# A hybrid decoder trunk on eight cores: attention values with values stationary, and a fifth folded slab summed by VectorE

## The chip, the cores and the metric

The kernel runs on all 8 cores of one Trainium2 chip. Each core computes its own 64 of the 512 tokens and reads all weights itself; the cores exchange nothing. The time is the device time of the slowest core in microseconds (us), the median of several runs. The engines are TensorE (PE in the profile, PEld for its weight loads), VectorE (DVE), ScalarE (ACT), GpSimd (POOL) and SyncE (SP), which issues the loads of weights.

## The reference

One layer of a decoder trunk: token mixing by three causal branches, then a convolutional feed-forward part. Both are conditioned by `c` through matrix-vector products, whose rows are folded into 4 + 4 slabs (f0 to f7).

```python
shift, scale, gate = adaln(c, mix_mod_w, mix_mod_b)       # silu(c) @ w + b, in three
h = rmsnorm(x, mix_pre_g) * (1.0 + scale) + shift
proj = h @ w_in                                           # q, k, v, indexer, S5, GLA, gates
y_a = attention of each token over its 128 top-scored keys: softmax(q k^T / 8) v, 8 heads of 64
y_b = s5_mixer(...)                                       # state-space scan, gelu, GLU
y_c = gla_mixer(...)                                      # chunked gated linear attention
merged = sum_i sigmoid(gate_i) * (y_i @ w_branch[i])
x = x + gate * rmsnorm(merged @ w_out, mix_post_g)
shift, scale, gate = adaln(c, ffn_mod_w, ffn_mod_b)
x = x + gate * rmsnorm(conv_ffn(rmsnorm(x, ffn_pre_g) * (1.0 + scale) + shift), ffn_post_g)
```

## The kernel before

Each engine runs one list of instructions written out by hand, in program order, with waits on semaphores. There is no scheduler: the order in the code is the order on the engine, and a wait holds everything behind it.

Weights come as panels of 128 x 2048 float32 (1 MB), issued by SyncE in the order of the list `EARLY` (first half) and then `LATE`. Every panel has a slot: 0 to 3 are the region `ring`, 12 and 13 lie in `r2`, 14 and 15 in `r3`, and late panels also take 4 to 9 (`h_hi`, `h_lo`, `highs`) and 10, 11 (`r1`). SyncE waits before each load until the slot's last panel has been used (`panel_free`), then issues it, and goes on to the next; so one load that waits holds all behind it. Around the change the order is f3, f3, f4, f4, q, q, gkq, gkq, gv, f5, f5, gr, gv, f6, f6, gr, and then the gate slabs gl0, gl1, gl2.

TensorE goes through the slabs in this order. Slab k, slab v (`token_slab`, with the products of f3 and f4 in between: `rows_of(i, half)` multiplies one panel by `c` with four matmuls on 32 columns each, and `folded(i)` sums the four rows). Then S5's output in two halves (`s5_output`), q between them, and the turn of q. Then gkq, whose panels are split into a high part (ScalarE, `top`) and a low part (GpSimd, `low_part`, four pieces), so that three matmuls give one product. Then z for GLA's forget gate, gv, gr. Then a stretch in which attention, GLA and the gate slabs alternate (`filler`), and the three branches (`BRANCHES`), which use oT, then ybT, then yaT.

The slabs in `BY_VECTOR`, f5 and f6, are not multiplied by TensorE: VectorE forms the weighted sum of the rows (`row_sums_of`, lines 1323 and 1325, one scaling and seven multiply-adds for a slab), and TensorE only sums it over partitions (`folded`). VectorE's order is: the top-k of the indexer (lines 1290, 1292), the mask (1304 to 1309), the forget gate's z (1340, 1344), the sum of f5, the scan of the forget gate (1349 to 1357), the sum of f6, GLA's scaled keys, and then attention's masks (1435). The top-k waits in its middle until q's product is there.

Attention, for each head h: TensorE multiplies q and k (`s_use`), VectorE adds the mask and takes the minimum (1435), ScalarE takes the exponential and its row sum (894), TensorE turns the probabilities (`probs_turned`, 2016), ScalarE copies them out (671), and TensorE multiplies them with v (`values`). There the turned probabilities are the stationary operand (128 x 128) and v the moving one (64 columns), into `slow` by token; when all heads are done, VectorE divides by the row sums into `ytok`, and TensorE turns that to yaT (1680), which ScalarE copies to `ys[0]`. The three PSUM banks of `side` go round among scores and turned probabilities, four of `acc` among the rest.

Of the kernel before, what the change touches and what calls it, by code (L numbers as in the profile page):

```python
# [16 lines left out]
P = 128  # L17
# [70 lines left out]
EARLY_SLOTS = {PAN[name] + i: s[i] for names, s in ((("f1", "f2", "f3", "f4", "f5", "f6"), (1, 2)), (("gkq",), (2, 3)),  # L88
# [32 lines left out]
def slot(p):  # L121
# [22 lines left out]
BY_VECTOR = (5, 6)  # L144
# [7 lines left out]
                ("glu", 2), ("oT", 1), ("branch0", 2), ("ybT", 1), ("branch1", 2), ("yaT", 1), ("branch2", 2),  # L152
# [42 lines left out]
def build_program(nc):  # L195
# [19 lines left out]
    with ctx:  # L215
# [91 lines left out]
        probT, ytok, qT = tiles(r_ph[:, 0:1024], 2), r_ph[:, 1024:1536], tiles(r_ph[:, 1536:2048], NB)  # L307
# [26 lines left out]
        merged, merged_h = r_ph[:, 0:512], r_ph[:, 1536:1792]  # L334
# [15 lines left out]
        pv_done = sem("pv_done")  # L350
# [64 lines left out]
        def row_sums(i):  # L415
            return r_ph[:, BW * ((i + 1) % 2):BW * ((i + 1) % 2) + BW]
# [7 lines left out]
        def panel_at(p):  # L424

            region, first = next((r, f) for r, f in ((r3, 14), (r2, 12), (ring, 0)) if slot(p) >= f)
            return region[:, PW * (slot(p) - first):PW * (slot(p) - first) + PW]
# [127 lines left out]
        def _(pool):  # L555
# [73 lines left out]
            for p in LOW_BY_POOL:  # L629
                low_part(pool, p, low_pool)  # L630
# [3 lines left out]
            pool.memset(r3[:, 2048:2560], 0.0).then_inc(g_zero, 1)  # L634
            st.do(pool.memset(keep, 1.0))
            st.settle()
            pool.memset(keep.rearrange("p (c t) -> p c t", c=NC)[:, :, 0:1], 0.0).then_inc(g_zero, 1)
# [29 lines left out]
        def _(act):  # L667
# [143 lines left out]
            rows_copy(4)  # L811
# [3 lines left out]
            folded(4)  # L815
# [20 lines left out]
            act.wait_ge(valid_here, 48)  # L836
            for tt in range(NT):
# [50 lines left out]
            filler = {0: ("kt",), 1: ("gl0",), 3: ("gl1", "gelu"), 4: ("o",), 5: ("gl2", "root"), 6: ("zsig",), 8: ("oT",)}  # L888
            for i in range(HA + 1):
                if i < HA:  # L890
                    side_copied(act, s_use(i))
                    if i >= 2:
                        side_read(act, pt_use(i - 2))
# [1330 lines left out]
```

## Time and profile before

| | us |
|---|---|
| median of 3 runs (411.35 to 413.17) | 411.97 |
| the profiled execution, slowest core | 412.43 |
| its span, first to last instruction (core 7) | 410.7 |
| spans of the eight cores | 406.5 to 410.7 |
| TensorE busy | 383.5 (93%) |
| VectorE busy | 225.4 (55%) |
| ScalarE busy | 155.9 (38%) |
| GpSimd busy | 65.5 (16%) |

The span is what the views below cut up; 1.7 us of the profiled execution's time lie around it. Busy time of matmuls contains their modelled ends, so a busy TensorE is not one at its peak. Loads move 103 MB through SyncE's queue in the span.

### The profile page before, as it was taken

How to read it: one execution, taken by the hardware profiler on the slowest of the kernel's cores; microseconds unless marked ns; L12 is line 12 of the kernel's file. 1: busy time of each engine (PE TensorE's matmuls, PEld its weight loads, DVE VectorE, ACT ScalarE, POOL GpSimd, SP SyncE). 2: the span in 40 equal slices, each digit the busy share in tenths (PEclk: the TensorE clock that was granted, in tenths of full speed). 3: DMA queues.
4: the chain of work that ended last, by engine and by line, in shares of the span. 5: the costliest groups of instructions: out<-in, count | busy, mean ns of one | idle time of the engine just before them, and what ended most of it. 6: DMA issues, size and time to landing. Idle time of an engine off the chain costs nothing.

```text
span 410.7 us, 6831 instructions; the slowest of 8 cores (406.5 to 410.7 us)
## 1 busy us (share of the span) xinstructions
PE 383.5 (93%) x2722; PEld 219.7 (53%) x2722; DVE 225.4 (55%) x584; ACT 155.9 (38%) x291; POOL 65.5 (16%) x94
## 2 busy tenths in 40 slices
PE   0898999999989999998999999999999999999994
PEld 0665676677667675875633553555335333344531
DVE  1579599999999999929903301032222303333731
ACT  4733254532430114471246524653123215433630
POOL 1100324104007014738300000000500000000000
PEclk9899999999989999999999999999999999999999
DMA  8999997209874959352899999999999999999971
GB/s 219 326 325 326 331 337 227 105 2 183 226 227 159 309 179 336 135 211 102 247 270 327 340 341 332 338 309 340 322 338 336 304 330 335 340 341 322 299 283 26
DMA packets 21599, 109.66 MB, mean 267 GB/s; under 512 B 2336, under 2 KB 2480, under 8 KB 13888
## 3 DMA queue, kind: packets, MB, share of 16 engines
q1 hardware_dynamic: 19168, 103.03, 76.2%
q0 software_dynamic: 2256, 6.05, 6.4%
q8 instruction: 21, 0.34, 0.3%
q10 hardware_dynamic: 144, 0.15, 0.1%
q14 instruction: 10, 0.08, 0.1%
HBM read 106.47 MB, written 1.57 MB: 263 GB/s over the span
## 4 chain that ended last, share of the span: by engine, by line
PE 63%; DVE 22%; DMA 5%; ACT 5%; issue 3%; SPq 0%; DVEq 0%; ACTq 0%
PE bank L1552 59%; DVE r_ph L1325 3%; DMA ring<-panels 3%; DMA r<-x 2%; DVE r_tmp L1014 1%; PE bank L2121 1%; DVE r_tmp L1017 1%; DVE r_tmp L1015 1%; DVE r_tmp L1016 1%; DVE r_tmp L1164 1%; DVE work L1195 1%; DVE r L1169 1%; PE bank L1680 1%; DVE r_kv L1137 1%; ACT r_tmp L919 1%
## 5 line engine op out<-in xcount | busy, mean ns | idle before, releaser
L1527 DVE SCALAR_TENSOR_TENSOR r_tmp<-r_u,cols_sb,r_tmp 128x64 f32<-128x64 f32 x88 | 20.8, 281 | 28.8 <-ACT r_tmp L982 27.2
L1552 PE MATMUL bank<-h_hi_r,highs_r 128*128 128x512 f32 x80 | 32.5, 406 | 1.5 <-ACT h_hi_r L671 1.5
L1552 PE MATMUL bank<-ring,r_s 128*32 128x256 f32 (+2 forms) x192 | 30.9, 472 | 1.3 <-DMA ring<-panels 1.3
L1552 PE MATMUL bank<-h_lo_r,highs_r 128*128 128x512 f32 x80 | 31.5, 394 | 0.2
L1552 PE MATMUL bank<-r,r_kv 128*32 128x256 f32 (+2 forms) x256 | 31.1, 449 | 0.6 <-ACT r_kv L671 0.6
L1552 PE MATMUL bank<-highs_r,h_hi_r 128*128 128x512 f32 (+1 forms) x72 | 28.9, 401 | 0.9 <-POOL ring_r L517 0.7
L1552 PE MATMUL bank<-highs_r,h_lo_r 128*128 128x512 f32 (+1 forms) x72 | 28.0, 389 | 0.0
L1552 PE MATMUL bank<-ring_r,h_hi_r 128*128 128x512 f32 (+1 forms) x72 | 27.8, 386 | 0.0
L517 POOL TENSOR_TENSOR ring_r<-ring,highs_r 128x512 fp32r<-128x512 f32 x16 | 22.4, 1430 | 22.6 <-ACT highs_r L671 22.6
L1552 PE MATMUL bank<-h_hi_r,ring_r 128*128 128x512 f32 x64 | 25.1, 392 | 0.2 <-DVE ring_r L1147 0.2
L671 ACT ACTIVATE r_ph<-bank 128x512 f32<-128x512 f32 (+2 forms) x21 | 10.8, 520 | 30.9 <-PE bank L1552 28.3
L1552 PEld LDWEIGHTS bank<-r,r_kv 128*32 128x32 f32 (+2 forms) x256 | 13.2, 123 | 17.4 <-issue 13.6
L1552 PE MATMUL bank<-r_kv,r_ph 128*128 128x64 f32 (+2 forms) x96 | 21.9, 387 | 0.4 <-ACT r_ph L671 0.4
L671 ACT ACTIVATE highs_r<-ring 128x2048 fp32r<-128x2048 f32 (+1 forms) x12 | 17.8, 1482 | 9.6 <-DMA ring<-panels 9.6
L1552 PEld LDWEIGHTS bank<-ring,r_s 128*32 128x32 f32 (+2 forms) x192 | 11.4, 127 | 18.6 <-issue 15.0
L1552 PEld LDWEIGHTS bank<-h_hi_r,highs_r 128*128 128x128 f32 x80 | 15.0, 188 | 9.5 <-issue 6.7
L1552 PE MATMUL bank<-ring,r_kv 128*32 128x256 f32 (+1 forms) x168 | 19.9, 455 | 0.0
L671 ACT ACTIVATE r_kv<-bank 128x512 f32<-128x512 f32 (+1 forms) x16 | 9.2, 581 | 26.5 <-PE bank L1552 25.6
L1552 PEld LDWEIGHTS bank<-highs_r,h_hi_r 128*128 128x128 f32 x72 | 14.0, 194 | 7.6 <-issue 3.4
L1435 DVE CUSTOM_DVE_ANT_0 r_tmp<-bank,mb 128x512 f32<-128x512 f32 x8 | 5.4, 687 | 22.0 <-PE bank L1552 22.0
L1552 PEld LDWEIGHTS bank<-h_lo_r,highs_r 128*128 128x128 f32 x80 | 15.0, 188 | 4.1 <-DVE h_lo_r L1150 0.8
L1552 PEld LDWEIGHTS bank<-r_kv,r_ph 128*128 128x128 f32 (+2 forms) x96 | 12.8, 189 | 7.6 <-issue 5.9
(362 smaller groups left out, 730.4 us busy)
## 6 DMA issues: line engine op xcount, KB each, us to landing
ring<-panels SPq DMA_DIRECT2D x48, 1024.0 KB, 13.4
r<-panels SPq DMA_DIRECT2D x24, 1024.0 KB, 23.8
h_hi<-panels SPq DMA_DIRECT2D x8, 1024.0 KB, 23.3
h_lo<-panels SPq DMA_DIRECT2D x8, 1024.0 KB, 23.5
highs<-panels SPq DMA_DIRECT2D x8, 1024.0 KB, 24.3
r<-x SPq DMA_DIRECT2D x4, 512.0 KB, 9.0
u_dram<-r_u POOLq DMA_DIRECT2D x1, 1024.0 KB, 5.0
r_u<-u_dram POOLq DMA_DIRECT2D x8, 128.0 KB, 8.6
```

The source lines that it names most:

```text
L517: eng.tensor_tensor(low_at(p)[:, cut], panel_at(p)[:, cut], high_at(p)[:, cut].bitcast(F32), ALU.subtract).then_inc(signal, 1)
L671: act.activation(dst, src, ACT.Copy, scale=scale).then_inc(signal, 1)
L919: act.activation((junk, junk_h)[i], src, ACT.Square, accum_out=stat[:, first + i:first + i + 1]).then_inc(y_sq, 1)
L1014: st.do(tt_(t[0], ar, br, ALU.mult))
L1015: st.do(tt_(t[1], ai, bi, ALU.mult))
L1016: st.do(tt_(t[2], ar, bi, ALU.mult))
L1017: st.do(tt_(t[3], ai, br, ALU.mult))
L1137: ts(hT[:, k], hT[:, k], pre[:, k:k + 1], mod[:, k:k + 1], ALU.mult, ALU.add).then_inc(h_whole, 1)
L1325: ins = stt(row_sums(i), w, c, row_sums(i), ALU.mult, ALU.add)
L1435: dve.tensor_tensor_reduce(logit[:, i % 2], side(n)[:, :], mb, -(DH ** -0.5), 3.0e38, ALU.add, ALU.min, amax[:, i:i + 1]).then_inc(side_ou ...
L1527: stt(cb[:, j % 2, r, q], uT[:, j % 2, r, q, 2 - back:2 - back + OWN], col("conv_w", (2 - back) * 2 * NF + ch), cb[:, j % 2, r, q], ALU.mu ...
L1552: ins = pe.matmul(dst, w, moving, start=start, stop=stop, **kw)
```

## The change

1. f4 joins `BY_VECTOR`: its four `rows_of` products on TensorE (two panels), ScalarE's copy of the rows and its fold behind slab v are gone. VectorE sums it right behind the mask, f5 right behind f4, both ahead of z; f6 stays. The fold of f4 is done in slab gv, behind the last tile of its first half.
2. f4's panels leave slots 1 and 2 for 10 and 11, in `r1`. The S5 states lie there until VectorE has copied the last of them (line 1283, `state_ready`), so SyncE waits for that before f4. `EARLY` is unchanged: q and gkq are issued behind f4.
3. GpSimd clears the regions for GLA ahead of the last low part instead of behind it.
4. Attention goes by pairs of heads. VectorE masks two heads, and divides the probabilities of each by their sum before they are turned (`divided`); ScalarE takes two exponentials in a row; gelu moves behind the exponentials of head 5, oT's copies between the last two copies of turned probabilities. Values are stationary now: v (128 x 64 columns) is loaded, and the turned probabilities (128 own tokens) move; two heads alternate on the two halves of the array's columns. The result comes out turned, so the division at the end, `ytok` and the turn yaT are gone, and ScalarE copies `slow` to `ys[0]`.

```diff
-EARLY_SLOTS = {PAN[name] + i: s[i] for names, s in ((("f1", "f2", "f3", "f4", "f5", "f6"), (1, 2)), (("gkq",), (2, 3)),
+EARLY_SLOTS = {PAN[name] + i: s[i] for names, s in ((("f1", "f2", "f3", "f5", "f6"), (1, 2)), (("f4",), (10, 11)), (("gkq",), (2, 3)),
...
-BY_VECTOR = (5, 6)
+BY_VECTOR = (4, 5, 6)
...
                     side_read(sp, SIDE["y"])
+                elif p == PAN["f4"]:
+                    sp.wait_ge(state_ready, 2)
                 sp.dma_start(panel_at(p), panels[p]).then_inc(panel_in[slot(p)], 16)
...
-                if i == BY_VECTOR[0]:
+                if i == BY_VECTOR[1]:
                     side_read(dve, SIDE["y"])
-                elif i >= BY_VECTOR[0] + 2:
-                    fold_done(dve, i - 2)
...
+            row_sums_of(4)
+            row_sums_of(5)
             for a in range(2):
                 n = SIDE["z"] + a
...
-            row_sums_of(5)
...
+            def divided(h):
+
+                dve.wait_ge(p_ready, h + 1)
+                st.do(dve.reciprocal(asum[:, h:h + 1], asum[:, h:h + 1]))
+                st.settle()
+                ts(prob[:, h % 2], prob[:, h % 2], asum[:, h:h + 1], None, ALU.mult).then_inc(p_scaled, 1)
...
-                elif tt % 2:
-                    rows_of(3 + half, tt // 2)
+                elif tt % 2 and not half:
+                    rows_of(3, tt // 2)
...
             tokens(ACC["q"], PAN["q"], h_own, NK, BW, every, True)
-            folded(4)
             s5_output((2, 3))
...
-                if tt == 0 and half:
+                if half and tt == 0:
                     folded(5)
+                elif tt == 3 and not half:
+                    folded(4)
...
-            def values(h):
+            def values(pair):
+                for h in (2 * pair, 2 * pair + 1):
+                    side_copied(pe, pt_use(h))
                 for j in range(NT):
-                    mm(slow[:, DH * h:DH * h + DH], probT[:, h % 2, P * j:P * j + P], v_sb[:, j, DH * h:DH * h + DH],
-                       j == 0, j == NT - 1, pv_done if h == HA - 1 and j == NT - 1 else None)
+                    for h in (2 * pair, 2 * pair + 1):
+                        mm(slow[DH * (h % 2):DH * (h % 2) + DH, P * pair:P * pair + P], v_sb[:, j, DH * h:DH * h + DH],
+                           probT[:, h % 2, P * j:P * j + P], j == 0, j == NT - 1,
+                           pv_done if h == HA - 1 and j == NT - 1 else None, skip_group_check=True)
...
-                elif at == 1:
-                    slow_copied(pe, SLOW["pv"])
-                    turn(ACC["yaT"], ytok, NB)
```

SyncE's queue, from the loads of f3 on. Before: the four waits for `gemv_used` are f3 and f4, then q (`front_used`, `gemv_used`), gkq's first (`gemv_used`) and second (`acc_done`), gv.

```order
L532 DMA ring<-panels 128x2048 [waits gemv_used] x4
L532 DMA ring<-panels 128x2048 [waits front_used]
L532 DMA ring<-panels 128x2048 [waits gemv_used] x2
L532 DMA ring<-panels 128x2048 [waits acc_done]
L532 DMA ring<-panels 128x2048 [waits front_used]
```

The same place in the changed kernel:

```order
L537 DMA ring<-panels 128x2048 [waits gemv_used] x2
L537 DMA r<-panels 128x2048 [waits state_ready]
L537 DMA r<-panels 128x2048
L537 DMA ring<-panels 128x2048 [waits front_used]
L537 DMA ring<-panels 128x2048 [waits gemv_used] x2
L537 DMA ring<-panels 128x2048 [waits acc_done]
L537 DMA ring<-panels 128x2048 [waits front_used]
```

f4's two loads go to `r` (r1) behind a wait for the S5 states, and q and gkq stand behind them.

TensorE at the end of attention, from the GLU product (`ring,r_u`, `h_hi,r_u`) to the first branch (`h_hi,r_s`). Before:

```order
L1552 MATMUL bank<-h_hi,r_u 128x512 [waits panel_in4] x2
L1552 MATMUL bank<-r_kv,r_ph 128x64 [waits side_out0]
L1552 MATMUL bank<-r_kv,r_ph 128x64 x3
L1680 MATMUL bank<-ident,r 128x128 [waits acc_out0,o_ready]
L1680 MATMUL bank<-ident,r 128x128 x3
L2016 MATMUL bank<-ident,r_tmp 128x128 [waits p_ready,side_out1]
L2016 MATMUL bank<-ident,r_tmp 128x128 x3
L1552 MATMUL bank<-r_kv,r_ph 128x64 [waits side_out1]
L1552 MATMUL bank<-r_kv,r_ph 128x64 x3
L2016 MATMUL bank<-ident,r_tmp 128x128 [waits p_ready,side_out2]
L2016 MATMUL bank<-ident,r_tmp 128x128 x3
L1552 MATMUL bank<-r_kv,r_ph 128x64 [waits side_out1]
```

In the changed kernel:

```order
L1601 MATMUL bank<-h_hi,r_u 128x512 [waits panel_in4] x2
L1601 MATMUL bank<-r_ph,r_kv 64x128 [waits side_out1,side_out0]
L1601 MATMUL bank<-r_ph,r_kv 64x128 x7
L1729 MATMUL bank<-ident,r 128x128 [waits acc_out0,o_ready]
L1729 MATMUL bank<-ident,r 128x128 x3
L2070 MATMUL bank<-ident,r_tmp 128x128 [waits p_scaled,side_out1]
L2070 MATMUL bank<-ident,r_tmp 128x128 x3
L2070 MATMUL bank<-ident,r_tmp 128x128 [waits p_scaled,side_out2]
L2070 MATMUL bank<-ident,r_tmp 128x128 x3
L1601 MATMUL bank<-h_hi,r_s 64x512 [waits acc_out1,acc_out2,panel_in5,acc_out0]
```

Three heads' products (four matmuls each) became one pair of eight, and nothing stands any more between the turns of heads 6 and 7 and the first branch.

VectorE behind the mask, in the changed kernel (before, the z rows, here the last two, came first, and only the sum of f5 followed):

```order
L1338 TENSOR_SCALAR mb<-mb 128x512 [waits vstep]
L1350 TENSOR_SCALAR r_tmp<-r,cpad 128x512 [waits panel_in10]
L1352 SCALAR_TENSOR_TENSOR r_tmp<-r,cpad,r_tmp 128x512 [waits vstep] x3
L1352 SCALAR_TENSOR_TENSOR r_tmp<-r,cpad,r_tmp 128x512 [waits panel_in11,vector_used]
L1352 SCALAR_TENSOR_TENSOR r_tmp<-r,cpad,r_tmp 128x512 [waits vstep] x3
L1350 TENSOR_SCALAR r_ph<-ring,cpad 128x512 [waits panel_in1,side_done]
L1352 SCALAR_TENSOR_TENSOR r_ph<-ring,cpad,r_ph 128x512 [waits vstep] x3
L1352 SCALAR_TENSOR_TENSOR r_ph<-ring,cpad,r_ph 128x512 [waits panel_in2,vector_used]
L1352 SCALAR_TENSOR_TENSOR r_ph<-ring,cpad,r_ph 128x512 [waits vstep] x3
L1369 TENSOR_SCALAR r<-bank,cols_sb 128x512 [waits f_abs,side_done] x2
L1373 TENSOR_TENSOR r<-r 128x1024 [waits f_exp,side_out1,side_out0]
```

Both sums now stand between the mask and z.

## Rows read from the trace of the kernel before

**Rows 1.** The page, chain of work that ended last: shares by engine.
```profile
PE 63%; DVE 22%; DMA 5%; ACT 5%; issue 3%; SPq 0%; DVEq 0%; ACTq 0%
```

**Rows 2.** Windows, core 7: stretch, length, busy (x) of PE, PEld, DVE, ACT, POOL, PEclk, DMA share, GB/s.
```profile
185.00:217.00 32.00, 28.65 (x104) 16.52 (x104) 20.59 (x27) 10.07 (x13) 13.53 (x16) 1.00 0.72 211
217.00:249.00 32.00, 31.56 (x274) 15.11 (x276) 8.00 (x24) 15.61 (x27) 0.55 (x1) 1.00 1.01 337
337.00:389.00 52.00, 52.00 (x484) 22.36 (x481) 20.27 (x85) 24.58 (x66) 0.00 (x0) 1.00 1.00 328
...
395.00:400.00 5.00, 5.00 (x26) 1.58 (x24) 0.00 (x0) 1.14 (x2) 0.00 (x0) 1.00 0.54 228
```

**Rows 3.** The chain in order of time, last down matmuls: start, us, what.
```profile
389.30 15.62 PE bank L1552 x72
```

**Rows 4.** Timeline of SyncE's queue: start, us, what is issued.
```profile
136.08 0.83 SPq L532 DMA_DIRECT2D ring<-panels  x2
...
150.37 0.80 SPq L532 DMA_DIRECT2D ring<-panels  x2
...
202.55 4.04 SPq L547 DMA_DIRECT2D ring<-panels  x3
```

**Rows 5.** Timeline, VectorE's last copy of the S5 states.
```profile
145.10 0.88 DVE L1283 COPY r_ph<-r 64x512 f32<-64x512 f32 x2
```

**Rows 6.** Timeline of TensorE: f4's first product, q, first of gkq, first of gv.
```profile
142.58 1.06 PE L1552 MATMUL bank<-ring,cpad 128*32 128x512 f32 x8
...
151.99 7.13 PE L1552 MATMUL bank<-ring,r_s 128*128 128x512 f32 x16
...
162.13 0.19 PEld L1552 LDWEIGHTS bank<-h_hi_r,highs_r 128*128 128x128 f32 x1
...
178.68 0.48 PE L1552 MATMUL bank<-highs_r,h_hi_r 128*128 128x512 f32 x1
```

**Rows 7.** Timeline of ScalarE: the high part of gkq's first panel.
```profile
156.31 1.91 ACT L671 ACTIVATE highs_r<-ring 128x2048 fp32r<-128x2048 f32 x1 [5.34 <-DMA ring<-panels]
```

**Rows 8.** Windows of 3 us, columns as in rows 2.
```profile
141.00:144.00 3.00, 3.00 (x18) 1.55 (x17) 2.83 (x5) 0.60 (x1) 0.00 (x0) 1.00 1.01 418
...
153.00:156.00 3.00, 3.00 (x9) 1.33 (x8) 2.86 (x7) 0.00 (x0) 0.00 (x0) 1.00 0.93 352
```

**Rows 9.** Timeline of TensorE: the fold of f5, gr, gl0's second panel.
```profile
195.20 1.02 PE L1552 MATMUL bank<-r_ph,ones 128*1 128x512 f32 x2 [1.25 <-DVE r_ph L1325]
...
205.16 3.67 PE L1552 MATMUL bank<-ring,r_s 128*128 128x512 f32 x8 [0.54 <-DMA ring<-panels]
...
216.90 3.80 PE L1552 MATMUL bank<-ring,r_s 128*64 128x512 f32 x40 [0.76 <-DMA ring<-panels]
```

**Rows 10.** Windows of 1 us of TensorE: length, busy (x), PEclk, DMA share, GB/s.
```profile
119.00:120.00 1.00, 1.00 (x4) 0.62 1.18 303
...
122.00:123.00 1.00, 1.00 (x4) 0.67 0.98 369
```

**Rows 11.** Timeline of VectorE: the multiply-adds of f5, then of f6.
```profile
185.95 9.10 DVE L1325 SCALAR_TENSOR_TENSOR r_ph<-ring,cpad,r_ph 128x512 f32<-128x512 f32 x7
...
200.20 5.47 DVE L1325 SCALAR_TENSOR_TENSOR r_ph<-ring,cpad,r_ph 128x512 f32<-128x512 f32 x7
```

**Rows 12.** Groups of instructions by shape: the products of values, 146 to 320 us.
```profile
L1552 PE MATMUL bank<-r_kv,r_ph 128*128 128x64 f32 x64 | 8.3, 272 | 0.0
```

**Rows 13.** Timeline: kv, scores of heads 4 and 5, turn of head 7, copies of o.
```profile
230.15 2.41 PE L1552 MATMUL bank<-r 128*64 128x128 f32 x32
...
246.29 1.12 PE L1552 MATMUL bank<-r_kv,r_ph 64*128 64x512 f32 x2
...
247.86 1.12 PE L1552 MATMUL bank<-r_kv,r_ph 64*128 64x512 f32 x2 [0.44 <-ACT r_ph L671]
...
278.14 0.63 PE L2016 MATMUL bank<-ident,r_tmp 128*128 128x128 f32 x4 [0.73 <-ACT r_tmp L894]
278.38 1.13 ACT L882 ACTIVATE r_s<-bank,cols_sb 128x128 f32<-128x128 f32 x4
```

More of the change, by code:

```diff
@@ L424, in panel_at @@
         def panel_at(p):
-            region, first = next((r, f) for r, f in ((r3, 14), (r2, 12), (ring, 0)) if slot(p) >= f)
+            region, first = next((r, f) for r, f in ((r3, 14), (r2, 12), (r1, 10), (ring, 0)) if slot(p) >= f)
             return region[:, PW * (slot(p) - first):PW * (slot(p) - first) + PW]
@@ L886, in gla, with exps, turned_copy @@
                     act.activation(stat[:, 20:24], stat[:, 16:20], ACT.Sqrt).then_inc(o_root, 1)
[L888 to L893, printed above, removed]
-                    act.activation(prob[:, i % 2], logit[:, i % 2], ACT.Exp, scale=-1.0, bias=amax[:, i:i + 1],
-                                   accum_out=asum[:, i:i + 1]).then_inc(p_ready, 1)
-                for part in filler.get(i, ()):
-                    if part.startswith("gl"):
-                        gl_gate(int(part[2]))
-                    else:
-                        gla(part)
-                if i >= 1:
-                    side_copy(pt_use(i - 1), probT[:, (i - 1) % 2])
+            def exps(h):
+                side_copied(act, s_use(h))
+                if h >= 2:
+                    side_read(act, pt_use(h - 2))
+                act.activation(prob[:, h % 2], logit[:, h % 2], ACT.Exp, scale=-1.0, bias=amax[:, h:h + 1],
+                               accum_out=asum[:, h:h + 1]).then_inc(p_ready, 1)
+            def turned_copy(h):
+                side_copy(pt_use(h), probT[:, h % 2])
+            exps(0)
+            gla("kt")
+            exps(1)
+            gl_gate(0)
+            turned_copy(0)
+            turned_copy(1)
+            exps(2)
+            exps(3)
+            gl_gate(1)
+            turned_copy(2)
+            turned_copy(3)
+            exps(4)
+            exps(5)
+            gla("gelu")
+            gla("o")
+            gl_gate(2)
+            turned_copy(4)
+            gla("root")
+            turned_copy(5)
+            exps(6)
+            exps(7)
+            gla("zsig")
+            turned_copy(6)
+            gla("oT")
+            turned_copy(7)
             act.wait_ge(grow_ready, 1)
             acc_copy(ACC["ybT"], ys[1].rearrange("p a t -> p (a t)"))
-            acc_copy(ACC["yaT"], ys[0].rearrange("p a t -> p (a t)"))
+            act.wait_ge(pv_done, 1)
+            copy(ys[0].rearrange("p a t -> p (a t)"), slow[:, :], slow_out)
             def gates_copy(i, dst, width):
@@ L1896, in _ @@
             tokens(ACC["q"], PAN["q"], h_own, NK, BW, every, True)
-            folded(4)
             s5_output((2, 3))
@@ L2030, in _ @@
                     probs_turned(i - 1)
-                if i >= 2:
+                if i % 2 == 0 and 2 <= i < HA:
                     if i == 2:
                         slow_copied(pe, SLOW["fold6"])
-                    side_copied(pe, pt_use(i - 2))
-                    values(i - 2)
+                    values(i // 2 - 1)
             def gate_rows(i):
```

89 lines of the change are left out of this document (54 added, 35 removed).

## The prediction

> **What bounds the kernel now.** I read the chain of work that ended last first: TensorE holds 63% of it and VectorE 22% [rows 1]. VectorE's part lies before 120 us, where the change touches nothing; from there TensorE is the chain, and what matters is how long it computes and how long it waits. Next the windows by stage [rows 2]: between 185 and 217 us TensorE is busy for 28.65 of 32 us, so 3.4 us are waits; from 337 to 389 it never stops. The same rows show the DMA engines full (share 1.00) in the late part, and still working in 395 to 400. That could be a second bound: the load stream ends at about 395 + 0.54 x 5 = 397.7 us. The last of the matmuls on the chain end at 389.30 + 15.62 = 404.9 us [rows 3], 72 records in 15.62 us, so the last panel's eight take 1.7 us and that panel is needed at 403.2 us. The stream has 5.5 us in hand; a gain beyond that would be cut off. Third, the SyncE queue [rows 4], because the change puts one load in another place of memory behind a new wait, and every later load is issued behind it.
>
> **The loads of the fifth folded slab (f4) and of q.** Before, SyncE issued f4's second panel and q's first together at 136.08 us [rows 4], q's second after f4's next product; TensorE began q at 151.99 us [rows 6]. Now f4 goes into r1, which holds the S5 states until VectorE has copied them out, and SyncE waits for that copy. Its two instructions end at 145.10 + 0.88 = 146.0 us [rows 5], and nothing ahead of them on VectorE is changed. SyncE now sits until 146.0 us and then issues f4, f4, q, q, gkq, gkq at once. What a queued panel costs is read from the pair gkq: issued at 150.37 us, the first was used by ScalarE at 156.31 us [rows 4, 7], 5.9 us later. The rate was 352 GB/s [rows 8], 3.0 us for a panel of 1.05 MB, so it is 2.9 us of start and 3.0 us per panel in line. q's first panel is third: 146.0 + 2.9 + 9.0 = 157.9 us. gkq's first is fifth: 163.9 us, 7.6 us later than before.
>
> TensorE is there earlier than before, since f4's two matrix-vector panels in slab v are gone: the row of one shows 1.06 us [rows 6], both 2.1 us. It reaches q at 149.9 us and stands for 8.0 us. So the 2.1 us are not won; they lengthen this wait.
>
> From q's first matmul to gkq's first it was 162.13 - 151.99 = 10.1 us [rows 6]; the fold of f4 leaves this stretch, and two such records cost 1.0 us [rows 9]: 9.2 us. Then the clock: behind the wait at 117 us, TensorE shows four slices of 1 us below full speed, 0.62, twice 0.50, and 0.67 (first and last in [rows 10]), thus at the lower level of 1.2 GHz for most of them, which is 1.7 us of lost work. A wait of 8 us will do at least that. gkq begins at 157.9 + 9.2 + 1.7 = 168.8 us, **6.7 us later**. Its own panel, 7.6 us later with about 1 us in hand, gives nearly the same. Bounds: at 418 GB/s [rows 8] a panel takes 2.5 us, q is there at 156.4 us, and with no loss by the clock gkq is 3.5 us late; at 328 GB/s, as in the late part [rows 2], and with the clock loss doubled it is 9 us late.
>
> **What is late next, and what is won back by 217 us.** VectorE: the mask is behind q through one wait (it reads q's signal in the middle of the top-k), so it ends about 2 us later, at 176 us. Now the sums of f4 and f5 stand there, ahead of the forget gate's z. Seven multiply-adds took 9.10 us in f5, where GpSimd worked beside them, and 5.47 us in f6 [rows 11]; the two sums take 12 to 19 us and end between 188 and 195 us. z comes from TensorE 6.7 us later than it did, and its consumers, ScalarE's exponentials behind the slab gr, are not due before 217 us. I cost the move at nothing; beyond about 205 us it would delay the sum of f6 and the first late loads.
>
> Slab gv began at 178.68 us [rows 6] and its end is the start of gr less the wait there, 205.16 - 0.54 = 204.6 us [rows 9]: 25.9 us. Behind the fold (195.20 + 1.0 = 196.2 us) three of its eight tile passes took 8.4 us, so eight take 22.5 us, and with the fold 23.5 us. The rest, 2.4 us, was waiting: 1.25 us for VectorE's sum of f5 [rows 9], the remainder for GpSimd's low parts, which shared the time with that sum. In the new order both are early: the sum is done before 195 us and needed at 200 us. That saves 2.4 us; the fold of f4, now in gv, costs 1.0 us. So **-1.4 us**. gr's panel and the second panel of gl0 were late by 0.54 and 0.76 us [rows 9]; they are released by VectorE's sum of f6 and by gv's first half, which hardly move, while TensorE comes later: **-1.3 us**. At the first late slab TensorE is 6.7 - 1.4 - 1.3 = 4.0 us behind.
>
> **Attention.** Before, values took 64 records, 8.3 us [rows 12]. Now a pair of heads takes 16 records of 64 columns of weights against 128 moving columns, alternating halves of the array. The kv product has this form: 32 records in 2.41 us [rows 13], so 1.2 us for a pair, 4.8 us for all. The ends of records overlap the next ones, so I take not 3.5 but **-3.0 us**; no gain, if the pairs were no faster, is the other bound, and -4 the best. The scores of heads 4 and 5 started 1.57 us apart, because ScalarE did the gelu ahead of the copy that frees a bank (0.44 us of it shows as a wait, [rows 13]); two records of 512 columns take 0.9 us (16 of q took 7.13 us, [rows 6]). Gelu is moved behind: **-0.7 us**. The last transpose waited 0.73 us for head 7's exponential [rows 13], which now comes before the GLU product: **-0.7 us**. The turn of y_a goes, four transposes as in that row: **-0.6 us**. Against this, the products of head 6 no longer lie between the turn of o and the first branch, which needs ScalarE's four copies (1.13 us, [rows 13]). They stand behind ScalarE's copy of head 6 (0.6 us and 0.2 us to get going), and TensorE has only head 7's turn, 0.45 us, to do meanwhile: **+1.5 us**. The new divisions (eight, each near half of the 0.8 us of a multiply-add [rows 11], plus a reciprocal) lie on VectorE, which is busy for 8.0 of 32 us there [rows 2]; each is ready while TensorE is in a gate slab of 5 us. I cost them at nothing. Sum -3.5 us.
>
> **The sum.** 6.7 - 1.4 - 1.3 - 3.5 = +0.5 us on the profiled execution of 412.4 us. That one lies 0.4 us over the median, so I go from the median: 412.0 + 0.5 = **412.5 us**. The load stream is no obstacle: TensorE ends no sooner, and 5.5 us are in hand.
>
> **Rivals.**
> First, q's panels land later than third and fourth in line (slower). A panel counts as landed only when the slowest of 16 engines is through. For this speaks gl0's second panel: issued with its neighbours in the row of 202.55 us [rows 4], it was used at 216.90 us [rows 9], although three panels at 3.0 us would have needed 9. Against it, those shared the engines with small stores, while after 146 us there is none, and the pair gkq landed one by one. If each of the six takes what was seen there, q lands some 3 us later, at 161 us: 415.5 us. It decides from q at 159.7 us on (slower by 0.5%).
> The page "DMA: Bandwidth & Descriptors" of the Trainium skill, section on queues, rings and completion order, says that each engine consumes its descriptors in ring order, but that completion is not first in, first out over a queue; by the first half the forecast stands, by the second this rival does.
> Second, the clock stays down through all of q and of S5's output (slower): 9 us of work at half the speed instead of 3.4 us, up to +5 us more, 417.5 us; a wait this long is nowhere in the trace between matmuls.
> Third, the wait at q is shorter (faster): 418 GB/s, no clock loss, +3.5 instead of +6.7 us: 409.3 us. The short bursts before 149 us ran at that rate, a queue of six panels on all eight cores hardly will.
> Fourth, the change does not bring what it says: pairs of heads cost the same as before, +3.0 us, 415.5 us. The kv row speaks against it.
> Fifth, the queue is held but q does not wait, for a reason I don't see: then all gains stand and the load stream cuts them off at 5.5 us, 406.5 us.
>
> **Chances.** Forecast within 0.5% 0.42; first and second rival 0.24; fourth, and waits in the new attention order that I missed, 0.09; third 0.20; fifth 0.05. A measurement of this kernel tells about 0.5%, 2.1 us, from no change. Faster 0.25, same 0.42, slower 0.33. The range takes in the third rival and the first with a part of the second: 409.0 to 416.2 us; the likeliest case alone is 410 to 414.5.
>
> **What would show it.** A wait of 7 to 9 us for a DMA ahead of q's first matmul near 150 us, at a lower clock behind it; gkq begins at 168 to 170 us; no wait for VectorE's row sums in gv; a pair of heads in 1.2 us; TensorE level with before when the third branch ends, near 299 us. The forecast is wrong if q begins before 155 us or after 160 us, or if the copy of o makes TensorE wait for more than 2 us.

## The result, and the profile after

The changed kernel takes 415.06 us (median of 7 runs, 414.20 to 416.36) where the kernel before takes 413.17 us beside it (median of 7): a ratio of 1.0059, 95% interval 1.0032 to 1.0087, or **+2.4 us**. The forecast was +0.5 us, 412.5 us, in a range of 409.0 to 416.2. The loss is small but clear of the noise; the forecast had thought a change of less than 2.1 us likeliest. One execution of the kernel before (435.82 us), and some of the kernels below, ran with a pair of cores at a much lower clock; the ratios leave them out.

The profiled execution took 415.71 us. The spans of the cores lie further apart than in the kernel before (406.5 to 410.7 us):

```profile
core 0: 412.4 us, clock 0.980
core 1: 406.1 us, clock 0.990
core 2: 406.3 us, clock 0.986
core 3: 413.6 us, clock 0.976
core 4: 406.5 us, clock 0.984
core 5: 412.0 us, clock 0.984
core 6: 411.6 us, clock 0.981
core 7: 405.9 us, clock 0.986
```

Of each pair (0 and 1, 2 and 3, and so on) one core is now faster than it was (1, 2, 4 and 7, by 1.5 to 4.8 us) and the other slower (0, 3, 5 and 6, by 3.0 to 5.9 us). The time is that of the slowest, so I compare core 3 of the changed kernel with core 7 of the kernel before, each the slowest of its run.

The wait at q is there. SyncE's queue and TensorE on core 3 (start, us, what, and the idle time before it in brackets), first in the queue, then at q and at the first turn behind it:

```profile
144.50 0.80 SPq L537 DMA_DIRECT2D r<-panels  x2
145.35 3.54 SPq L537 DMA_DIRECT2D ring<-panels  x4
```

```profile
158.99 10.12 PE L1601 MATMUL bank<-ring,r_s 128*128 128x512 f32 x16 [10.14 <-DMA ring<-panels]
...
170.93 0.66 PE L1729 MATMUL bank<-ident,qtok 128*128 128x128 f32 x4
```

TensorE stood for 10.14 us (forecast 8.0) and then took 10.12 us for q, which took 7.13 us before [rows 6]. The windows of 1 us show why (length, busy of five engines, granted clock, DMA share, GB/s): from 152 us, inside the wait, until 165 us the clock is at its lower level (1.2 GHz), and q's first 6 us of work fall into that.

```profile
158.00:159.00 1.00, 0.01 (x1) 0.04 (x1) 0.93 (x4) 0.00 (x0) 0.00 (x0) 0.50 1.10 311
...
164.00:165.00 1.00, 1.00 (x2) 0.34 (x1) 0.00 (x0) 0.00 (x0) 0.00 (x0) 0.50 0.99 344
165.00:166.00 1.00, 1.00 (x4) 0.43 (x3) 0.00 (x0) 0.95 (x1) 0.00 (x0) 0.97 0.93 385
```

gkq's first weights are loaded at 171.32 us, 9.2 us later than in [rows 6], where 6.7 were forecast.

```profile
171.32 0.19 PEld L1601 LDWEIGHTS bank<-h_hi_r,highs_r 128*128 128x128 f32 x1
```

Next VectorE on core 3, from its wait for q in the top-k to the sum of f6 (the multiply-adds of f4, of f5, z, then f6):

```profile
169.16 3.13 DVE L1328 TENSOR_SCALAR r_u<-r_u,cols_sb 128x128 f32<-128x128 f32 x4 [6.48 <-PE bank L1601]
...
183.24 8.18 DVE L1352 SCALAR_TENSOR_TENSOR r_tmp<-r,cpad,r_tmp 128x512 f32<-128x512 f32 x7
191.33 0.48 DVE L1350 TENSOR_SCALAR r_ph<-ring,cpad 128x512 f32<-128x512 f32 x1
191.85 7.30 DVE L1352 SCALAR_TENSOR_TENSOR r_ph<-ring,cpad,r_ph 128x512 f32<-128x512 f32 x7
199.08 1.40 DVE L1369 TENSOR_SCALAR r<-bank,cols_sb 128x512 f32<-128x512 f32 x2
...
207.96 5.47 DVE L1352 SCALAR_TENSOR_TENSOR r_ph<-ring,cpad,r_ph 128x512 f32<-128x512 f32 x7
```

No row behind the first has idle time in brackets (nor have those left out): from there VectorE works without a gap until 207.96 + 5.47 = 213.43 us. Before, the sum of f6 ended at 200.20 + 5.47 = 205.67 us [rows 11]. The late loads follow it, and TensorE waits for the first of them, in gl0:

```profile
210.31 4.04 SPq L552 DMA_DIRECT2D ring<-panels  x3
214.39 2.85 SPq L552 DMA_DIRECT2D h_hi<-panels  x2
```

```profile
231.54 1.94 PE L1601 MATMUL bank<-h_hi,r_s 128*64 128x512 f32 x8 [1.61 <-DMA h_hi<-panels]
```

That is also what the chain of work that ended last shows on its way: the last multiply-add of f6, SyncE, then 17.11 us of a DMA, then TensorE to the end. Where TensorE held 63% of it before [rows 1] it holds 41%, since the chain is followed back only to VectorE's z at 199.81 us.

```profile
PE 41%; DMA 4%; DVE 4%; ACT 1%; issue 0%; SPq 0%; ACTq 0%
```

```profile
212.68 0.76 DVE r_ph L1352
213.46 0.38 SPq L552
213.88 0.47 SPq L552
214.39 17.11 DMA h_hi<-panels
231.54 4.45 PE bank L1601 x48
```

At that row TensorE is 8.1 us behind the kernel before (forecast at the first late slab: 4.0). In attention it wins 5.2 us back (forecast 3.5). The products of values as a group by shape; one head with what follows it in the kernel before; and one pair with what follows it now, then the first branch behind oT's copies and the turn of the merged rows:

```profile
L1601 PE MATMUL bank<-r_ph,r_kv 128*64 128x128 f32 x64 | 4.4, 279 | 0.0
```

```profile
237.94 1.10 PE L1552 MATMUL bank<-r_kv,r_ph 128*128 128x64 f32 x8
238.97 1.94 PE L1552 MATMUL bank<-h_lo,r_s 128*64 128x512 f32 x8
```

```profile
246.11 1.09 PE L1601 MATMUL bank<-r_ph,r_kv 128*64 128x128 f32 x16
247.03 1.89 PE L1601 MATMUL bank<-h_lo,r_s 128*64 128x512 f32 x8
...
283.03 1.94 PE L1601 MATMUL bank<-h_hi,r_s 128*64 128x512 f32 x8 [1.28 <-ACT r_s L889]
...
302.40 0.95 PE L1729 MATMUL bank<-ident,r_ph 128*128 128x128 f32 x6
```

The group is busy for 4.4 us against 8.3 [rows 12]. From start to start, one head took 238.97 - 237.94 = 1.03 us before, and a pair takes 247.03 - 246.11 = 0.92 us. The turn of the merged rows stands at 302.40 us; before, it stood at 299.50 us, and from there both kernels take 111.2 us to the end. So +8.1 - 5.2 = +2.9 us, which is the difference of the spans.

### The profile page after: what moved, and what is told of

It is laid out like the page before. It is cut to its first block, busy times and chain, and to the rows that moved or that the text cites. A ratio compares the mean times of both kernels' runs of the same rounds, so it can differ in the third digit from the quotient of the medians.

```text
span 413.6 us, 6814 instructions; the slowest of 8 cores (405.9 to 413.6 us)
## 1 busy us (share of the span) xinstructions
PE 377.3 (91%) x2702; PEld 215.4 (52%) x2702; DVE 240.5 (58%) x606; ACT 153.9 (37%) x289; POOL 65.0 (16%) x94
## 4 chain that ended last, share of the span: by engine, by line
PE 41%; DMA 4%; DVE 4%; ACT 1%; issue 0%; SPq 0%; ACTq 0%
PE bank L1601 38%; DMA h_hi<-panels 4%; DVE r_ph L1352 1%; PE bank L2174 1%; PE bank L2070 1%; ACT r_tmp L948 1%; PE bank L1729 1%; DVE r L1377 1%; DVE r L1373 0%; DVE r L1385 0%; DVE r_kv L1527 0%; ACT r_s L889 0%; DVE stat L1383 0%; SPq L552 0%; ACT stat L953 0%
## 5 line engine op out<-in xcount | busy, mean ns | idle before, releaser
L1601 PE MATMUL bank<-ring,r_s 128*32 128x256 f32 (+2 forms) x192 | 33.8, 488 | 10.3 <-DMA ring<-panels 10.3
L1601 PEld LDWEIGHTS bank<-ring,r_s 128*32 128x32 f32 (+2 forms) x192 | 12.6, 133 | 29.2 <-issue 26.2
L1801 PE MATMUL bank<-ident,r 128*128 128x128 f32 x32 | 6.0, 359 | 10.7 <-DVE r L1061 10.7
L1011 ACT ACTIVATE r_tmp<-r_u,cols_sb 128x64 f32<-128x64 f32 x44 | 15.3, 428 | 0.5
```

The lines of the kernel that those rows point to most:

```text
L1011: act.activation(cb[:, j % 2, r, q], uT[:, j % 2, r, q, 2:], ACT.Identity, scale=col("conv_w", 2 * 2 * NF + ch), bias=col("conv_b", ch)).t ...
L1601: ins = pe.matmul(dst, w, moving, start=start, stop=stop, **kw)
L1801: ins = pe.transpose(acc(n)[:, P * k:P * k + P], xtok[:, tt, BW * b + P * k:BW * b + P * k + P], ident[:, :])
```

## The experiments

All times below are given as the difference to the kernel before, from the ratio of each run times 412.0 us, since the kernels did not all run on the same chip.

**The two halves of the change, alone.** The first kernel has only the part on attention, the second only the part on f4 (with GpSimd's clearing moved, point 3 of the change).

> The kernel before with the attention part alone (pairs of heads, values stationary, division ahead of the turn, gelu later, no turn of y_a); f4 stays on TensorE and in slots 1 and 2. Theory A (the attention part is a gain that the waits ahead of it hide): from the turn of head 0 to the turn of the merged rows the changed kernel took 66.5 us against 71.7 us on core 3, so about 5 us less than the kernel before, ratio 0.988; the wait for oT's copies, 1.3 us, is there. Theory B (my forecast's sizes): 3.5 us less, ratio 0.9915. Theory C (the load stream is the second bound and has less in hand than 5.5 us): a wait for panels shows in the down product and the gain ends at 3 us or less.

> The kernel before with the f4 part alone (f4 to VectorE, its panels in r1 behind the S5 states, sums of f4 and f5 behind the mask); attention as before. Theory A (what the trace of the changed kernel says, core 3: 8.3 us late at the turn of head 0): 7 to 8 us slower, ratio 1.018. Theory B (my forecast's sizes: 6.7 late at gkq, 1.4 and 1.3 won back): 4.0 us slower, ratio 1.010. In both, TensorE waits 7 to 10.5 us for q's first panel.

Attention alone: ratio 0.9906 (0.9879 to 0.9934), **-3.9 us**. f4 alone: 1.0186 (1.0155 to 1.0218), **+7.7 us**. So the gain and the loss lie where the forecast put them, and the loss is larger than forecast (4.0). Together they would be +3.8 us; the whole change has +2.4. On the slowest core of the first kernel attention is shorter by 5.3 us, yet the time by 3.9. From the turn of the merged rows (293.96 us) to the end (406.3 us) it takes 112.3 us instead of 111.2. There the last down slabs wait for their panels, as on no core of the kernel before or of the changed one:

```profile
396.17 1.94 PE L1595 MATMUL bank<-r,r_u 128*64 128x512 f32 x8 [0.26 <-DMA r<-panels]
...
398.62 1.94 PE L1595 MATMUL bank<-ring,r_u 128*64 128x512 f32 x8 [0.51 <-DMA ring<-panels]
```

That is the load stream, which the forecast gave 5.5 us in hand: a gain of 5.3 us reaches it. In the changed kernel TensorE comes later and has no such wait, which is most of the difference between +3.8 and +2.4.

**f4's loads behind gkq's.** One line of the changed kernel:

```diff
-[PAN["f2"], PAN["v"], PAN["f2"] + 1, PAN["v"] + 1] + panels_of("f3", "f4", "q", "gkq") +
+[PAN["f2"], PAN["v"], PAN["f2"] + 1, PAN["v"] + 1] + panels_of("f3", "q", "gkq", "f4") +
```

> The changed kernel with one edit: the loads of f4 are issued behind those of q and gkq, not ahead of them. Theory A (the wait at q comes from the place of f4 in the queue, nothing else): no wait ahead of q, clock at full speed there, TensorE 9 to 11 us earlier at gkq than in the changed kernel; the end 6 to 9 us sooner than the changed kernel's, about 5.5 us sooner than before (ratio about 0.985), cut off by the load stream. Theory B (VectorE's two sums are then the next bound, since they stand ahead of the forget gate and of the sum of f6, whose panels' slots hold the first late loads): waits of TensorE for late panels of several us near gl0, total gain against before under 3 us.

The first run of this kernel gave 406.64 and 407.58 us, too few times for an interval; the same kernel again:

> The changed kernel with one thing else: SyncE issues the two panels of f4 behind those of q and gkq instead of ahead of them. The profiled execution of the same edit ended with spans of 401.9 to 405.5 us and no wait at q; this run is for an interval. Theory (the queue order is the whole of the loss against the forecast; every other step of the change came out near its size): 406.5 to 408 us, about 1.2 us below the attention part alone (408.3), which is the wait of the ones row on VectorE's sums that goes (1.4). Rival (the place of the two sums on VectorE and the later late loads cost something of their own): 409 us or more.

Ratio 0.9877 (0.9841 to 0.9913), **-5.1 us**, 407.1 us. No core waits at q, q takes its 7.13 us, and the cores span 400.8 to 403.7 us, no further apart than before. The order of six loads in one queue is worth 7.5 us, and this is a version that beats both kernels. But the waits from 185 us on have not all gone; on core 1:

```profile
189.80 1.02 PE L1601 MATMUL bank<-r_ph,ones 128*1 128x512 f32 x2 [1.25 <-DVE r_ph L1352]
```

and 1.63 us at gr and 1.87 us at gl0 on the same core, both for panels of the ring, where [rows 9] has 0.54 and 0.76.

The same reordering in the kernel that has only the part on f4:

> The kernel before with the part of the change that is about f4 (its sum on VectorE behind the mask, its own slot, its place among the folds), but with f4's loads behind gkq's, and no change in attention. Theory (without the queue f4's part is worth the wait of the ones row, 1.2 us, and the parts add up): 410.5 to 411.2 us, 8.5 to 9 us below the same kernel with f4's loads ahead of q's (419.7). Rival (f4's part has another cost of 1 to 2 us that attention's part hid): 412.5 to 414 us.

Ratio 0.9965 (0.9943 to 0.9986), **-1.4 us**, which is 9.1 us below the same kernel with f4 ahead. The parts add up: -1.4 - 3.9 = -5.3 against the -5.1 measured.

**What a queued panel costs.** No load of f4 at all (f4's part of the result is left out), and one panel ahead of q instead of two:

```diff
+                if p in (PAN["f4"], PAN["f4"] + 1):
+                    continue
...
-                    panel_here(dve, p)
+                    if i != 4:
+                        panel_here(dve, p)
```

```diff
-panels_of("f3", "f4", "q", "gkq") +
+panels_of("f3") + [PAN["f4"]] + panels_of("q", "gkq") + [PAN["f4"] + 1] +
```

> The changed kernel without f4's two loads, but with SyncE still waiting for the state ahead of q's (the sum on VectorE reads what lies there, so f4's part of the result is left out). Theory (the wait is the time of the bytes ahead of q's first panel in the queue, 3 MB of them with its own, one third each): q's first panel lands 5 to 6 us after its issue at about 144.5, at 150.5, so that TensorE waits 1 to 2.5 us and keeps its clock; the time is 407.5 to 408.5. Rival (transfers of the queue share the engines, so that a panel lands late because those behind it move too): the first panel of four lands after 9 us or more, TensorE waits 4 to 5 us at q on the slower core of a pair, the time is 410 to 412.

> The changed kernel with only the first panel of f4 ahead of q's, the second behind gkq's. Theory (each queued panel costs 3.3 to 4.2 us, as 1 MB at 250 to 320 GB/s): the wait at q is 10.1 - 4 = 6 us on the slower cores and 3.5 on the faster, and the clock still falls; the time is 410 to 411.5. Rival (panels share the engines): the wait falls by less than 2 us, and the time stays at 413.5 to 415.

Without the load: 0.9968 (0.9941 to 0.9994), **-1.3 us**. With one panel ahead: 1.0002 (0.9979 to 1.0025), **+0.1 us**, no difference. TensorE at q on core 0 and on core 1, without the load:

```profile
150.10 8.60 PE L1604 MATMUL bank<-ring,r_s 128*128 128x512 f32 x16 [2.48 <-DMA ring<-panels]
```

```profile
148.20 3.67 PE L1604 MATMUL bank<-ring,r_s 128*128 128x512 f32 x8 [0.75 <-DMA ring<-panels]
```

and with one panel ahead:

```profile
154.65 2.05 PE L1601 MATMUL bank<-ring,r_s 128*128 128x512 f32 x2 [6.86 <-DMA ring<-panels]
```

```profile
150.82 5.62 PE L1601 MATMUL bank<-ring,r_s 128*128 128x512 f32 x9 [4.48 <-DMA ring<-panels]
```

From SyncE's first issue to q's first panel, with 0, 1 and 2 panels ahead. The later core is the one of a pair (0 and 1, 2 and 3, and so on) that issues later, each by its own count of time; rows 0 and 1 are cores 0 and 1:

| panels ahead | later core of a pair | earlier core |
|---|---|---|
| 0 | 143.29 to 150.10: 6.8 us | 143.12 to 148.20: 5.1 us |
| 1 | 143.43 to 154.65: 11.2 us | 142.01 to 150.82: 8.8 us |
| 2 (changed kernel, cores 3 and 7, of two pairs) | 144.50 to 158.99: 14.5 us | 142.07 to 154.08: 12.0 us |

So a panel ahead costs 3.2 to 4.4 us, where the forecast took 3.0, and the panels do land in line: the forecast's model of the queue holds, its rate does not. The forecast's 11.9 us for the third in line is that of the earlier core. Without the load, the theory's landing (150.5 us) was met and its time (407.5 to 408.5 us) was not. One reason is that it counted no loss by the clock: behind a wait of 2.5 us, on the later core of a pair, q took 8.60 us. That is 1.5 us of the 2 to 3 missing. The kernel with one panel ahead lies between its two theories; the wait was 6.9 us where the first wanted 6.

**Is it gkq's panel as well?** f4's two panels between q's and gkq's.

```diff
-panels_of("f3", "f4", "q", "gkq") +
+panels_of("f3", "q", "f4", "gkq") +
```

> The changed kernel with f4's two panels between q's and gkq's. q's panels are then issued where they stood in the kernel before, and f4's hold back gkq's alone, whose high parts ScalarE splits before TensorE can turn its tokens. Theory (gkq's first panel is a second deadline right behind q's, with little in hand): issued behind the four ahead of it at 144 to 146, it lands near 162 to 165 as in the changed kernel, while TensorE, which kept its clock in q, is ready for it at 156.5; it waits 7 to 9 us there, its clock falls there instead, and the time is 412 to 415. Rival (only q's own deadline matters, and gkq's has the 8 us in hand that its high part shows in the changed kernel, where it is ready at 167 and used at 171): 407 to 409 us, as with f4 behind both.

1.0015 (0.9986 to 1.0045), **+0.6 us**: the time of the theory by another distribution. q is in time and keeps its clock; ScalarE gets gkq's first panel at 158.85 us, and the turn of q, whose copy is queued behind it on ScalarE, waits, 3.93 us on the later core (3) and 1.28 to 1.99 us on the earlier ones. So gkq's panel is a second deadline: q began 3.6 us sooner than in the kernel before (148.35 against 151.99 us), gkq no sooner (162.26 against 162.13). The rest of the loss came at the end, where that core waited for panels four times in the last slabs, 3.5 us together, against 0.5 to 2.3 us on the cores with f4's loads behind gkq's:

```profile
158.85 1.91 ACT L678 ACTIVATE highs_r<-ring 128x2048 fp32r<-128x2048 f32 x1 [12.04 <-DMA ring<-panels]
```

```profile
161.30 0.66 PE L1729 MATMUL bank<-ident,qtok 128*128 128x128 f32 x4 [3.93 <-ACT qtok L678]
...
395.98 1.94 PE L1601 MATMUL bank<-r,r_u 128*64 128x512 f32 x8 [1.29 <-DMA r<-panels]
```

**What the clock alone costs.** Small products into the free bank ahead of q keep TensorE busy through the wait:

```diff
+            acc_free(ACC["q"])
+            in_between(acc(ACC["q"]), 80)
             tokens(ACC["q"], PAN["q"], h_own, NK, BW, every, True)
```

> The changed kernel with 80 small matmuls (identity by identity, into q's bank, before its first product) in the place where TensorE waits for q's panel; they leave the result alone. Theory A (about 3 us of the loss behind the wait are the clock: q takes 10.1 us at half the clock instead of 7.1): q takes 7.1 us again, the end is 2 to 3 us sooner than the changed kernel's. Theory B (the clock's loss is hidden, since gkq's own panel and its low parts come late as well): q is faster, but gkq begins within 1 us of where it began, and the end stays within 1 us of the changed kernel's.

This one did not answer the question: 80 pairs took 18.1 us, q began at 164.7 to 167.8 us, long after its panel was there, and the profiled execution took 422.24 us. With 44:

> The changed kernel with 44 pairs of small matmuls into the free bank ahead of q's tokens. The 80 of the earlier run ended at 165.6 to 167.8, long after q's panel was there, at 0.226 us a pair; 44 take 9.9 us, which is the wait itself on the slower core of a pair (10.1). What stays is only the clock. Theory (the halved clock ahead of and in q costs 3 us more on top of the wait): q's product takes 7.1 us instead of 10.1, it begins at 159 as before on the slower cores, the span of the slowest core is 3 us shorter: 411.5 to 412.5 us. Rival (the late loads set the time from gl0 on, so that an earlier TensorE only waits longer there): 414.5 us or more, with a wait of 4 to 5 us ahead of gl0's high part.

The ratio is 1.0056 (1.0034 to 1.0079), **+2.3 us**, the same as the changed kernel, the rival's time, but not by its mechanism (no core waits at gl0). The clock stays at 1.00 and q takes 7.10 us, so the 3.0 us are won at first, but most of them are given back. On core 3 gkq begins at 169.18 us, 25.3 us after SyncE's issue, against 26.8 us in the changed kernel: half of the 3.0 us is gone before gkq. On core 1, whose span is 413.6 us although its loads were issued 1.5 us later than those of core 3 in the changed kernel, from the turn of q to z it is 16.9 us instead of 14.8, as gkq's own panels and low parts are now late; and between the rows of ones (the folds) of f4 and f5 5.2 us instead of 3.9:

```profile
160.93 7.10 PE L1601 MATMUL bank<-ring,r_s 128*128 128x512 f32 x16 [0.60 <-DMA ring<-panels]
...
204.24 0.50 PE L1601 MATMUL bank<-highs_r,h_hi_r 128*128 128x512 f32 x1 [0.98 <-POOL ring_r L520]
```

Against this the wait at gl0 is gone. Behind a panel that is late stand others that are as late; while TensorE ran at half its clock it was partly only using up time in which it would have waited for those.

**Is the sum on VectorE free?** f4's seven multiply-adds on one column instead of 512 (the rest of f4's part of the result is left out), in the changed kernel and in the one with f4's loads behind gkq's.

```diff
-                            ins = stt(row_sums(i), w, c, row_sums(i), ALU.mult, ALU.add)
+                            n = 1 if i == 4 else BW
+                            ins = stt(row_sums(i)[:, :n], w[:, :n], c, row_sums(i)[:, :n], ALU.mult, ALU.add)
```

> The changed kernel, but the seven multiply-adds of f4's sum on VectorE work on one column instead of 512, so that they take well under 1 us instead of 8.2 (f4's part of the result is left out but for one column). Nothing else is changed, neither a wait nor a load. In the changed kernel VectorE works without a gap from the mask's end at 181.7 to the end of f6's sum at 213.4 us, and the first late panels of gl0 are issued at 214.4. Theory (the time of f4's sum is not free: it delays f6's sum, and with it the late loads, for which TensorE waits 1.6 us at gl0 on the slowest core): f6's sum ends at 205 to 208 us, the wait at gl0 is gone, the time is 1.5 to 2 us shorter, 413 to 413.6 us. Rival (the first late panels come when the queue ahead of them is through, whatever VectorE does): the wait stays and the time is 415 us.

> The same edit (f4's multiply-adds on one column) on the kernel with f4's loads behind gkq's, where TensorE is 10 us earlier and VectorE just as busy: 174.1 to 203.0 us without a gap. Theory (there VectorE's three sums are the bound in 185 to 218 us: the row of ones waits 1.25 us for f5's sum, gr's panel and gl0's panels another 1.5 to 3.5 us together): these waits go for the most part, TensorE reaches attention 3 us earlier, and as far as the load stream's end allows it the time is 404 to 405.5 us against 407.1. Rival (these waits are the DMA rate's): 406.5 us or more.

For these two there is no ratio; I compare the spans of pairs of cores whose mean granted clock was above 0.965. In the changed kernel the wait at gl0 is gone on all such cores of the profile, so the theory's mechanism is there. Its 1.5 to 2 us are not: over all executions the longer span of such a pair was 411.6 us in the median (21 pairs, 410.4 to 413.1) against 412.0 with the full sum (28 pairs, 410.1 to 414.3), which is no clear difference. Where a part of the time went can be seen on core 3: the row of ones of f4 stands at 197.99 and that of f5 at 203.05 us, 5.1 us instead of 3.9, in waits for GpSimd's low parts. Those ran beside z's scan, and both took longer:

```profile
195.44 4.34 DVE L1378 TENSOR_TENSOR_SCAN r<-r 128x512 f32<-128x512 f32 x2
```

```profile
194.40 7.71 POOL L520 TENSOR_TENSOR ring_r<-ring,highs_r 128x512 fp32r<-128x512 f32 x4 [7.48 <-ACT highs_r L678]
```

In the changed kernel the scan took 2.34 us and the four low parts 6.15. With f4's loads behind gkq's the effect is clear:

```profile
core 6: 396.4 us, clock 0.997
core 7: 398.6 us, clock 0.991
```

With the full sum these two spanned 403.6 and 400.8 us, all eight 402.6 us in the median. Five pairs of this kernel, at clocks of 0.987 and more, spanned 396.4 to 399.5 us. The kernel before had its usual 404 to 412 us here on pairs at a clock above 0.965, so the chip does not explain it. Between 185 and 260 us no wait of 0.5 us is left on cores 6 and 7. In that kernel f4's sum costs 4 to 5 us (397.5 in the mean of the two against 402.6): VectorE is the bound between the mask and the first late loads. That is what there is at most to win by moving the sum out of this place; part of it would go to wherever it is done instead.

These spans also correct the forecast's second bound. It let the load stream cut off every gain beyond 5.5 us, yet these cores span 396.4 and 398.6 us, where those of the kernel before span 406.5 to 410.7, and wait only 0.30 and 0.36 us for a panel of the last slabs. The stream's end is not fixed: the first late loads were issued at 194.67 us (core 6) instead of 202.55 [rows 4], and the rest follows them.

## Why the forecast came out as it did

That the time came out within 2.6 us of the forecast is partly luck: the terms were off by +2.5 us (gkq), -0.4 (gv), +2.0 (from the fold of f6) and -1.7 (attention), so nearly half of the errors cancel.

**The queue: right in kind, too small.** "SyncE now sits until 146.0 us and then issues f4, f4, q, q, gkq, gkq at once" is what the rows show (144.5 us on core 3). "q's first panel is third: 157.9 us" was 158.99 us. The failed term is "2.9 us of start and 3.0 us per panel in line": it was read from a pair of panels that stood alone in the queue. Six at once, on both cores of a pair, cost 3.2 to 4.4 us each. TensorE also came to q 1.0 us earlier than forecast. So a wait of 10.1 instead of 8.0 us. The third panel took 14.5 us from its issue instead of 11.9; that q still began only 1.1 us later than forecast is due to the issue, which came 1.5 us sooner.

**The clock: right in kind, too small.** "1.7 us of lost work. A wait of 8 us will do at least that" took its length from [rows 10]; q alone lost 3.0 us. The run with 44 pairs shows that this term cannot simply be added or taken away: gkq's panel stands behind it. "Its own panel ... gives nearly the same" held to within 1.5 us there. gkq's start is +9.2 us instead of +6.7.

**gv: right.** The rows of ones no longer wait for VectorE on core 3, nor does gr for its panel. From gkq to the fold of f6 TensorE gains 2.3 us, where -1.4 and the part of gr, -0.5, were forecast.

**"I cost the move at nothing": too simple.** "It ends about 2 us later, at 176 us": the mask ended at 181.8 us, 7.5 us later than before. The forecast saw the wait for q in the middle of the top-k and the 5 us that lay in hand there (q ended at 159.1 us, VectorE came to it at 164.10). But q now ended at 169.1 us, so VectorE went on 5.1 us later, after 6.48 us of standing; the other 2.4 us are VectorE's instructions up to the mask's end, which took longer than before (the four of line 1328 took 3.13 us, 0.87 before), for a reason that no run isolates. The sums took 17.5 us, within the 12 to 19 forecast, and ended at 199.2 instead of 188 to 195. The forecast looked for harm only from 205 us on, but z, the scan and the sum of f6 are queued behind, and everything is without a gap. So it was wrong as well that gl0's loads "hardly move": the first late ones moved by 7.8 us [rows 4], and the waits in gl0 grew from 0.76 to 0.20 + 1.61 us instead of going. From the fold of f6 on TensorE lost 1.2 us where 0.8 were to be won. What VectorE's place is worth in the time depends on the rest: with f4's sum all but gone, the changed kernel showed no clear gain, the one with f4's loads last 4 to 5 us.

**Attention: -5.2 instead of -3.5 us.** From start to start the eight products of values took about 7.3 us before and take 3.8 us in four pairs now. That is the 3.5 us that the forecast had from the busy times; its cut ("not 3.5 but -3.0 us") was the error. The scores of heads 4 and 5 with the wait between them took 2.6 us before and take 1.4 us in one piece (-1.25, forecast -0.7); those of heads 6 and 7 gained 0.4 us that the forecast had not counted. The copies of oT made TensorE wait 1.28 us (forecast 1.5). The divisions made TensorE wait nowhere, as forecast.

The sum was then 9.2 - 2.3 + 1.2 - 5.2 = +2.9 us on the spans instead of +0.5. Of the signs that the forecast named, the wait for a DMA at q, the lower clock, gv without a wait for VectorE and the pairs of heads are there; gkq began at 171.3 instead of 168 to 170 us, and TensorE was not level but 2.9 us behind at the end of the third branch. Of the **rivals**, the first is nearest: q late by the queue, though q did not begin beyond its mark of 159.7 us. Its reason, that the six panels land together, is not what happened; it is the rate, and the second core of a pair. The page "DMA: Bandwidth & Descriptors" of the Trainium skill, section on queues, rings and completion order, says that each engine takes its descriptors in ring order: by that half, the table agrees. The second rival, clock down through all of q, happened in part (to 165 of 169 us); its price was also counted low, as 9 us of work at half the clock lose 9 us, 7.3 more than the 1.7 in the sum and not 5. The fifth, a time of 406.5 us without any wait at q, is close to the 407.1 us of the kernel with f4's loads last, but by luck: it took the 5.5 us of the load stream for a hard limit, which they are not, and the forecast's terms without that wait would add up to about -9 us, of which VectorE's sums took back 4 to 5.

## What to carry to other kernels

A load that is moved behind a wait on its queue takes all that is queued behind it along: look for the first deadline behind, and put the loads in the order of their deadlines, not of the folds. Price a panel in a queue by a stretch in which both cores of a pair load at full rate and the queue is as deep as it will be. And an engine with 11 us of idle time in a stretch [rows 2] has none if its own input comes late: follow it from the wait that the change moves to the next thing that someone else waits for.

## What the runs showed that I had not expected

**The cores of a pair split.** In the six profiles in which q's panels are released at once behind the S5 states and TensorE can be seen to wait for them, the core of a pair that issued first (by 0.1 to 2.8 us) waited less, or not at all, in all 24 pairs; in the table above the earlier core has q's panel 12.0 us after its issue, the later after 14.5. Each core's times are counted from its own first instruction, and the views do not show how far these lie apart, so what is said of a pair takes it that its cores start together. Core 2 and core 3 of the changed kernel, which issue at 142.19 and 144.50 us, in windows of 2 to 3 us:

```profile
144.00:146.00 2.00, 1.43 (x53) 1.46 (x57) 1.90 (x5) 0.17 (x1) 0.11 (x1) 1.00 0.89 369
146.00:149.00 3.00, 0.53 (x20) 0.26 (x11) 2.86 (x7) 0.00 (x0) 0.00 (x0) 1.00 1.00 412
149.00:152.00 3.00, 0.00 (x0) 0.00 (x0) 2.88 (x6) 0.00 (x0) 0.00 (x0) 0.53 1.07 371
```

```profile
146.00:149.00 3.00, 2.54 (x67) 1.88 (x65) 2.87 (x6) 0.60 (x1) 0.42 (x2) 1.00 0.68 240
149.00:152.00 3.00, 0.00 (x0) 0.00 (x0) 2.86 (x7) 0.00 (x0) 0.00 (x0) 0.90 1.03 320
```

The first moves 369 to 412 GB/s while it is alone or nearly so, the second starts at 240 and reaches 320; together they move some 650 to 690, if they start together. The "HBM Reference" page of the Trainium skill, section on the specifications, says that the two cores of a pair share the bandwidth of one domain, and that a core alone goes well above its share; the windows agree. Why the second also needs longer to issue its four ring loads (3.5 us against 2.2) was not tried.

**Even small instructions of VectorE took longer beside GpSimd's work.** Seven multiply-adds of one column took 1.75 us where GpSimd was idle (f4's loads behind gkq's, core 6) and 4.63 us beside its low parts (the changed kernel, core 3). With 512 columns they took 5.48 and 8.18 us at the same two places of those kernels. So which of VectorE's sums is slow is a matter of where it lies against GpSimd's work, and a sum moved out of GpSimd's way puts something else into it.
